# Gate and up projections of a SwiGLU FFN: from a folded norm to a plain normalised input, with the attention tables loaded in pieces

### What is the reference?

```python
def rms_norm(x, g):
    y = x * rsqrt(mean(x * x, axis=-1, keepdims=True) + EPS)
    return y * g

def adaln_input(h, mod, j, g):
    return rms_norm(h, g) * (1 + mod[:, :, 3 * j + 1]) + mod[:, :, 3 * j]

def swiglu(x, w_gu, w_down):
    gate, up = split(x @ w_gu, 2, axis=-1)
    return (silu(gate) * up) @ w_down

for i in range(2):                       # two layers
    m_ctx = silu(c_ctx) @ mod_w[i] + mod_b[i]
    m_lat = silu(c) @ mod_w[i] + mod_b[i]
    for each of the context tokens (128) and the latent tokens (256), with its own m:
        h += 0.5 * gate(m, 0) * swiglu(adaln_input(h, m, 0, norm_g[i, 0]), ffn1...)
        h += gate(m, 1) * mixer(adaln_input(h, m, 1, norm_g[i, 1]))    # attention, then gated MLP
        h += 0.5 * gate(m, 2) * swiglu(adaln_input(h, m, 2, norm_g[i, 2]), ffn2...)
```

### Which lines change?

In pairs 0 to 2 of an FFN everything is computed as before. Beside pairs 1 and 2 the kernel now also makes the plain input x2 = h x factor x (1 + scale) x gain + shift, four tiles of 128 features beside each pair: VectorE multiplies by the factor, ScalarE scales and shifts and copies the high part, VectorE subtracts for the low part. Pairs 3 to 10 multiply x2, 384 columns; ScalarE takes Silu straight from PSUM, and VectorE multiplies with up straight from PSUM. x2 lies in SBUF where the spare panel and the attention tables lie at other times, so the bias table is loaded in four pieces, and the other tables behind them, between the panels of the first down projection. The window mask is now part of the bias table in memory. Modulation blocks go from pairs 1 and 2 to later places; their number is the same.

```diff
@@ -48,12 +48,12 @@
 Q_END = 165
 
 
-MOD_GU = GU - 1
-MOD_DN = (8, 8, 8)
-MOD_IN, MOD_OUT, MOD_SG = 4, 2, 4
-MOD_AT = (8, 32, 50)
-MOD_M = MOD_AT[0] + MOD_GU + MOD_DN[0]
-MOD_V = MOD_AT[2] + MOD_GU + MOD_DN[2]
+MOD_AT = (8, 32, 48)
+MOD_FROM = (2, 3, 3)
+MOD_DN = (9, 8, 8)
+MOD_IN, MOD_OUT, MOD_SG, MOD_OUT1 = 4, 2, 6, 2
+MOD_M = 26
+MOD_V = 64
 
 NORM_OF = (0, 2, 3, 5)
@@ -146,6 +151,9 @@
             hi_x = sb("hi_x", [P, PW], F32R, scope=s)
             lo_x = sb("lo_x", [P, PW], F32R, scope=s)
         with ExitStack() as s:
+            x2_hi = sb("x2_hi", [P, KD, T], F32R, scope=s)
+            x2_lo = sb("x2_lo", [P, KD, T], F32R, scope=s)
+        with ExitStack() as s:
             bias = sb("bias", [P, 2, NH, NLAT], scope=s)
             vc_na = sb("vc_na", [P, NH * HD], scope=s)
             vc_g = sb("vc_g", [P, KVW], scope=s)
@@ -266,10 +276,10 @@
         dve_steps = [0]
 
 
-        def loop_pairs(f, eng, pair, straight=1, first=0):
-
-
-            block = lambda g: MOD_AT[f] + g - 1 if f < 3 and g else None
+        def loop_pairs(f, eng, pair, straight=3, first=0):
+
+
+            block = lambda g: MOD_AT[f] + g - MOD_FROM[f] if f < 3 and g >= MOD_FROM[f] else None
             for g in range(first, straight):
                 pair(g, 0, block(g))
...
@@ -350,9 +360,10 @@
                         mod_block(block + j0 - 2, 2 * i)
                 step(0, 0, False)
                 step(1, 0, False)
-                step(2, 0, blocks > 0)
-                spare()
-                steps_beside_blocks(sp, 3, max(0, blocks - 1), n, step)
+                for j, load in enumerate(between):
+                    step(2 + j, 0, j < blocks)
+                    load()
+                steps_beside_blocks(sp, 2 + len(between), max(0, blocks - len(between)), n, step)
 
             def spare_panel(f):
                 sp.dma_start(raw_x[:, :], panels[Q_END + f].rearrange("p n -> p n")).then_inc(spare_in, 16)
@@ -364,18 +375,20 @@
                         panel(up_panel(f, g0), ii)
                     if b is not None:
                         mod_block(b, ii)
-                    if f == 0 and g0 == 2:
-                        load_tables()
-
-                loop_pairs(f, sp, pair, straight=(3, 5, 1, 1)[f], first=1 if f == 0 else 0)
+
+                loop_pairs(f, sp, pair, first=1 if f == 0 else 0)
+
+            def load_bias(qt, half):
+                def load():
+                    sp.wait_ge(pe_done, down_panel(0))
+                    at = slice(NH // 2 * half, NH // 2 * half + NH // 2)
+                    sp.dma_start(bias[:, qt, at, :], na_bias[:, qt, at, :]).then_inc(bias_in, 16)
+                return load
 
...
             def load_tables():
-                sp.wait_ge(spare_pe, 1)
-                sp.dma_start(bias[:, :, :, :], na_bias).then_inc(bias_in, 16)
                 sp.dma_start(vc_na[:, :], cv_na[0, 0].rearrange("s h d -> s (h d)")).then_inc(tab_in, 16)
                 sp.dma_start(vc_g[:, :], cv_g[0, 0].rearrange("s h d -> s (h d)")).then_inc(tab_in, 16)
                 sp.dma_start(ropeT[:, :, :, :], rope.rearrange("c (a p) d -> p c a d", p=P)).then_inc(tab_in, 16)
-                sp.dma_start(maskT[:, :], mask).then_inc(tab_in, 16)
                 sp.dma_start(na_gain[:, :], na_gains).then_inc(tab_in, 16)
                 for n, g in enumerate((na_k_g, g_q_g, g_k_g)):
                     sp.dma_start(gain[:, n, :], g[0].rearrange("(o d) -> o d", o=1).to_broadcast([P, HD])).then_inc(tab_in, 16)
@@ -400,7 +413,8 @@
                     spare_panel(0)
 
             gate_up(0)
-            down(down_panel(0), GU, MOD_AT[0] + MOD_GU, MOD_DN[0])
+            down(down_panel(0), GU, mod_behind(0), MOD_DN[0],
+                 [load_bias(qt, half) for qt in range(2) for half in range(2)] + [load_tables])
             for g in range(9):
                 panel(Q_IN0 + g, 0)
                 if g == 2:
@@ -422,18 +436,18 @@
                 spare_panel(1)
 
             def spare_behind_down():
-                sp.wait_ge(spare_lo, 2)
+                sp.wait_ge(pe_done, down_panel(1))
                 spare_panel(2)
 
             def spare_behind_gate():
                 sp.wait_ge(mul_done, UPAIR + 8)
...
@@ -564,17 +578,36 @@
                     act.wait_ge(spare_pe, f)
                 nc.scalar.activation(hi_x[:, :], raw_x[:, :], ACT.Copy).then_inc(spare_hi, 1)
 
+            def shifted(f, k):
+
+                base = (NORM_OF[f] // 3 * NMOD + 3 * (NORM_OF[f] % 3)) * KD
+                act.wait_ge(x2_scaled, KD * f + k + 1)
+                for cond, cols in ((0, CTX), (1, LAT)):
+                    last = nc.scalar.activation(sq[:, k % 4, cols], sq[:, k % 4, cols], ACT.Identity,
+                                                bias=modT[:, base + k, cond:cond + 1], scale=aT[:, k, cond:cond + 1])
+                last.then_inc(x2_shifted, 1)
+                act.wait_ge(x2_shifted, KD * f + k + 1)
+                nc.scalar.activation(x2_hi[:, k, :], sq[:, k % 4, :], ACT.Copy).then_inc(x2h_done, 1)
+
             def ffn(f):
                 def pair(g0, ii, b):
                     done = PAIRS[f] + g0 + ii
                     split(gate_panel(f, g0 + 1) if g0 == 0 else gate_panel(f, g0) + 2, ii)
-                    act.wait_ge(gs_done, GU * f + g0 + ii + 1)
-                    for a in range(2):
-                        for cond, cols in ((0, CTX), (1, LAT)):
-                            last = nc.scalar.activation(tmp[:, a, cols], tmp[:, a, cols], ACT.Silu,
-                                                        bias=tmp[:, a, T + cond:T + cond + 1])
+                    if g0 < 3:
+                        act.wait_ge(gs_done, 3 * f + g0 + 1)
+                        for a in range(2):
+                            for cond, cols in ((0, CTX), (1, LAT)):
+                                last = nc.scalar.activation(tmp[:, a, cols], tmp[:, a, cols], ACT.Silu,
+                                                            bias=tmp[:, a, T + cond:T + cond + 1])
+                    else:
+                        act.wait_ge(pe_done, gate_panel(f, g0) + 1 + 2 * ii)
+                        act.wait_ge(actl_done, done)
+                        last = nc.scalar.activation(tmp[:, 0:2, 0:T], ps[:, gate_bank(g0):gate_bank(g0) + 2, 0:T], ACT.Silu)
                     last.then_inc(silu_done, 1)
                     split(up_panel(f, g0) + 2, ii)
+                    if g0 in (1, 2):
+                        for k in range(4 * g0 - 4, 4 * g0):
+                            shifted(f, k)
                     act.wait_ge(mul_done, done + 1)
                     nc.scalar.activation(act_hi[:, bass.ds(2 * g0 + 2 * ii, 2), :], tmp[:, 0:2, 0:T], ACT.Copy) \
                         .then_inc(acth_done, 1)
@@ -837,23 +870,24 @@
             def ffn(f):
                 def pair(g0, ii, b):
                     done = PAIRS[f] + g0 + ii
-                    turn = GU * f + g0 + ii
+                    turn = 3 * f + g0
+                    if g0 >= 3:
+                        plain_pair(g0, ii, b, done)
+                        return
                     if g0 == 0:
                         split(gate_panel(f, 1), 0)
                         factor(NORM_OF[f])
                     gate, up = ps[:, gate_bank(g0):gate_bank(g0) + 2, 0:XT], ps[:, up_bank(g0):up_bank(g0) + 2, 0:XT]
                     factors = sqsum[:, None, :].to_broadcast([P, 2, XT])
-                    dve.wait_ge(pe_done, gate_panel(f, g0) + 1 + 2 * ii)
+                    dve.wait_ge(pe_done, gate_panel(f, g0) + 1)
                     if f or g0:
                         dve.wait_ge(actl_done, done)
                     nc.vector.tensor_tensor(tmp[:, 0:2, :], gate, factors, ALU.mult).then_inc(gs_done, 1)
                     if g0:
-                        split(gate_panel(f, g0) + 2, ii)
-                    if b is not None:
-                        mod_sum(b, ii)
-                        mod_out(b, ii)
-                    if g0:
-                        dve.wait_ge(pe_done, up_panel(f, g0) + 1 + 2 * ii)
+                        split(gate_panel(f, g0) + 2, 0)
+                        for k in range(4 * g0 - 4, 4 * g0):
+                            nc.vector.tensor_tensor(sq[:, k % 4, :], h[:, k, :], sqsum[:, 0:T], ALU.mult).then_inc(x2_scaled, 1)
+                        dve.wait_ge(pe_done, up_panel(f, g0) + 1)
                     else:
                         dve.wait_ge(spare_pe, f + 1)
                     nc.vector.tensor_tensor(tmp[:, 2:4, :], up, factors, ALU.mult).then_inc(us_done, 1)
@@ -865,7 +899,32 @@
                                                                   tmp[:, 2 + a, T + cond:T + cond + 1], tmp[:, a, cols],
                                                                   ALU.add, ALU.mult)
                     last.then_inc(mul_done, 1)
+                    split(up_panel(f, g0) + 2, 0)
+                    if g0:
+                        for k in range(4 * g0 - 4, 4 * g0):
```

(105 more changed lines are left out.)

### Where does the old version spend its time?

How to read it: one execution, slowest core, us unless ns; L and a number is a source line. 1 busy time by engine, 2 the same in 40 slices (tenths; PEclk the granted TensorE clock), 3 DMA queues, 4 the chain that set the end, 5 groups by cost and what they waited for, 6 DMA issues and landing times.

```text
span 1588.4 us, 23570 instructions
## 1 busy us (share of the span) xinstructions
PE 1541.1 (97%) x9183; PEld 1511.4 (95%) x9183; DVE 1106.8 (70%) x1501; ACT 588.1 (37%) x814; POOL 71.5 (5%) x55
## 2 busy tenths in 40 slices
PE   6999999989989999999999999998999999999999
PEld 6899999989749999999999999998999999999999
DVE  6868787867887877878878788776654355454423
ACT  3333332254474433332343333226434244333321
POOL 2000000023100100000020000001000010000000
PEclk9999999989999999999999999998999999999999
DMA  9255555635223354565635545563623432333332
GB/s 384 96 215 208 188 198 199 239 114 186 81 70 135 122 207 174 177 232 212 225 111 204 189 165 204 214 236 111 234 81 132 152 113 106 117 122 132 119 119 93
DMA packets 49648, 262.72 MB, mean 165 GB/s; under 512 B 6704, under 2 KB 7984, under 8 KB 27568
## 3 DMA queue, kind: packets, MB, share of 16 engines
q1 hardware_dynamic: 49584, 261.82, 45.2%
HBM read 259.57 MB, written 2.23 MB: 165 GB/s over the span
## 4 chain that ended last, share of the span: by engine, by line
PE 87%; DVE 5%; issue 3%; ACT 2%; DMA 2%; SPq 1%; POOL 1%; DVEq 0%; ACTq 0%; POOLq 0%
PE ps L1132 25%; PE ps L1131 25%; PE ps L1133 25%; PE ps L1165 3%; PE ps L1166 2%; PE ps L1168 2%; DVE mprod L746 1%; DMA raw_x<-panels 1%; ACT w_hi L506 1%; PE ps L1351 1%; PE ps L1434 1%; DVE x_lo L809 1%; DVE w_lo L738 1%; DMA raw<-panels 1%; PE ps L1211 0%
## 5 line engine op out<-in xcount | busy, mean ns | idle before, releaser
L506 ACT ACTIVATE w_hi<-raw 128x2048 fp32r<-128x2048 f32 x165 | 316.2, 1917 | 662.3 <-PE ps L1133 521.8
L1131 PE MATMUL ps<-x_hi,w_hi 128*128 128x386 f32 (+1 forms) x1536 | 524.4, 341 | 12.7 <-DVE x_lo L809 8.5
L738 DVE TENSOR_TENSOR w_lo<-raw,w_hi 128x2048 fp32r<-128x2048 f32 x163 | 373.2, 2290 | 233.0 <-ACT w_hi L506 231.9
L1132 PE MATMUL ps<-x_lo,w_hi 128*128 128x386 f32 (+1 forms) x1536 | 523.2, 341 | 0.0
L1133 PE MATMUL ps<-x_hi,w_lo 128*128 128x386 f32 (+1 forms) x1536 | 521.8, 340 | 0.0
L746 DVE SCALAR_TENSOR_TENSOR mprod<-mraw,cB 128x1024 f32<-128x1024 f32 x256 | 313.1, 1223 | 7.4
L1131 PEld LDWEIGHTS ps<-x_hi,w_hi 128*128 128x128 f32 x1536 | 290.6, 189 | 15.9 <-issue 6.7
L1132 PEld LDWEIGHTS ps<-x_lo,w_hi 128*128 128x128 f32 x1536 | 291.5, 190 | 0.5
L1133 PEld LDWEIGHTS ps<-x_hi,w_lo 128*128 128x128 f32 x1536 | 290.7, 189 | 0.0
L1133 PE MATMUL ps<-act_hi,w_lo 128*128 (+1 forms) x832 | 279.6, 336 | 0.0
L1131 PE MATMUL ps<-act_hi,w_hi 128*128 (+1 forms) x832 | 279.6, 336 | 0.0
(11 more groups left out here) (142 smaller groups left out, 1107.7 us busy)
## 6 DMA issues: line engine op xcount, KB each, us to landing
raw<-panels SPq DMA_DIRECT2D x165, 1024.0 KB, 5.0
mraw<-mod_rows SPq DMA_DIRECT2D x128, 512.0 KB, 3.5
mshift<-mod_rows SPq DMA_DIRECT2D x8, 512.0 KB, 15.8
raw_x<-panels SPq DMA_DIRECT2D x4, 1024.0 KB, 5.3
mscale<-mod_scale SPq DMA_DIRECT2D x6, 512.0 KB, 12.5
bias<-na_bias SPq DMA_DIRECT2D x1, 2048.0 KB, 8.2
h<-x_in_t SPq DMA_DIRECT2D x1, 1536.0 KB, 11.2
out<-h SPq DMA_DIRECT2D x4, 384.0 KB, 2.6
```

Source lines behind the costliest of these rows:

```text
L506: nc.scalar.activation(w_hi[q0 % 2][:, :], raw[q0 % 2][:, :], ACT.Copy).then_inc(hi_done, 1)
L738: nc.vector.tensor_tensor(w_lo[q0 % 2][:, :], raw[q0 % 2][:, :], w_hi[q0 % 2][:, :].bitcast(F32), ALU.subtract).then_inc(lo_done, 1)
L1131: mm(out, w[0][:, cols], xs[0], start=start, stop=False)
L1132: mm(out, w[0][:, cols], xs[1], start=False, stop=False)
```

### How long did it take before?

| | |
|---|---|
| time before, median of 3 | 1591.44 us (1590.52 to 1593.1) |
| the profiled execution's own time | 1590.23 us |
| its span | 1588.4 us |
| TensorE matmul busy (PE) | 1541.1 us, 97% |
| VectorE busy (DVE) | 1106.8 us, 70% |
| ScalarE busy (ACT) | 588.1 us, 37% |
| GpSimd busy (POOL) | 71.5 us, 5% |
| mean granted TensorE clock | 0.989 |
| share of the DMA engines, main queue | 45.2% |
| line 1133, x_hi with w_lo, 386 columns | 1344 matmuls, mean 340 ns |
| line 1133, x_hi with w_lo, 384 columns | 192 matmuls, mean 339 ns |
| line 1133, act_hi with w_lo, 384 columns | 256 matmuls, mean 336 ns |

### What was expected?

TensorE was taken to bound the kernel: 1591.4 us, minus 11 saved, plus 33.6 of waits and 4 at half clock, gave 1618, rounded to 1617 us, with a range of 1608 to 1626.

### Faster or slower?

The kernel now needs 2.2% more time.

The changed kernel takes 1625.66 us (median of 4 runs, 1622.96 to 1627.78) against 1590.98 us (median of 4) of the kernel before: a ratio of 1.0218, 95% interval 1.0203 to 1.0233, or 34.7 us more. The profiled execution took 1622.96 us and its span is 1621.2 us, so the trace has 32.8 of them.

What follows compares the result with a forecast made beforehand.

Steps and rivals of the forecast that it cites:

- one wait per FFN: Ahead of gate 3, TensorE idles 8.4 us for split, four tiles and last x2_lo; four times, 33.6 us.
- the work moved on the engines beside the path costs nothing: Removed mask addition, moved modulation blocks and table loads lie beside TensorE on engines with slack; priced at zero.
- TensorE waits for nothing inside the gate/up pairs: TensorE, busy 97% of the span, has no waits in these pairs, so only its own time and new waits count.
- The term for the clock: After each idle stretch ahead of gate 3, half clock costs 0 to 2 us, about 4 us in all.
- The saving: In pairs 3 to 10, 3,072 matmuls on x2 save 3.75 ns each, 11.5 us in all.
- the plain panels run at the pace of the down panels: In pairs 3 to 10, x2 runs at act_hi's pace, 173.75 ns a matmul against 177.5 with x_hi.
- The other side: ScalarE's shifts of pair 2 finish beside up 2, so no stall and only the saving remains: 1580 us; faster had chance 0.04.

### Why was the prediction right, and where its sum was off?

The prediction was 1617 us with a range of 1608 to 1626, and slower with a chance of 0.94; the kernel takes 1625.7 us, 34.7 more than before. The direction and the cause were right. That the time still lay inside the range is in part luck: it is 0.3 us under the upper end, and 3.4 us that the prediction did not see worked in its favour, as told below.

The main cause of the loss is one wait per FFN. Pair 3's gate panel needs all eight tiles of the plain input, and ScalarE makes the last four only behind a panel split that must wait for TensorE to end the up panel of pair 2. The prediction put this at 8.4 us each, 33.6 in all: the split, the four tiles and the last low part. The trace shows four waits of 8.6 us, 34.3 in all. With ScalarE's shifts ahead of that split, and the low parts right behind them, the wait was 3.0 us and the kernel took 1603.1 us: 22.6 us less, for 4 x 5.6 us of wait. That its profiled execution took 1615.2 us, with longer waits for other panels and one FFN more at a slower pace, leaves the size of this match uncertain; the wait itself was 3.0 us in all four FFNs.

That the work moved on the engines beside the path costs nothing was right on balance. With the tables in pieces, the folded mask and the moved modulation blocks, but without the plain input, and with the blocks summed beside the gate's split as before, the kernel took 1588.9 us, a ratio of 0.9993 (0.998 to 1.0005). With the plain input read from pair 5, so that it is ready, it took 1589.5 us. But the step that TensorE waits for nothing inside the gate/up pairs was wrong for the first FFN. There the kernel before waited 3.4 us ahead of pair 3's gate panel, for a panel whose load SyncE had issued behind the tables' loads, and lost another 1.6 us at half clock. The moved loads and blocks took this away and gave most of it back: in the kernel of 1588.9 us, 1.0 us among the first FFN's down panels and 2.7 us between there and the second FFN.

The term for the clock was right in kind and too small: 4 us in all, while the four restarts cost 8.8 us. TensorE came back at a granted clock of 0.50, 1.2 GHz, and its matmuls started 320 ns apart for 3.1 to 5.7 us, against 173 to 177 ns at 2.4 GHz. The prediction took 0 to 2 us each time; the traces show 1.6 to 2.8. The Trainium skill (TensorE: Matmul & The Clock Gate, Part 1: The HAM clock gate) has the same two states, a clock of 1.2 GHz after idling and 2.4 GHz after sustained work; this trace agrees, with 0.50 and 1.00.

The saving was put at 11 us and came to less. That the plain panels run at the pace of the down panels held in three FFNs, 8.32 us a panel against 8.51 before, 3.0 us for each. In the second FFN all panels, the down panels too, ran at 8.48 us, a net loss of 1.3 us there. So 7.6 us came of it.

The prediction's three terms add 26.6 us (33.6 + 4 - 11); the trace's add 35.5 us (34.3 + 8.8 - 7.6), 8.9 us more. Against that stand 3.4 us that the prediction did not see: 1.8 us of waits for panels and 1.6 us at half clock that the kernel before had and the changed one has not. So 32.1 us are accounted for, where the profiled spans differ by 32.8. The medians differ by 34.7, as the profiled execution was the fastest of the four (1623.0 to 1627.8 us). Written out, the prediction's sum is 1618.0, or 1617.5 with the unrounded saving, so the 1617 stands a little under its own terms.

The other side, the shifts done beside the up panel of pair 2, was priced at 1580 us. It did not happen, since the split's wait for its slot stands ahead of the shifts in ScalarE's program. The run that took the wait away altogether had 1589.5 us, not 1580. It saved on 6 pairs per FFN, not 8, and one late modulation block in the first FFN cost a wait of 8.2 us and 1.5 us at half clock behind it: TensorE waited for a panel whose load stood in SyncE's queue behind that block's loads.

### What carries over to other kernels?

Work that an engine does for the next stage must stand in its program ahead of the first wait that the bottleneck releases only at the stage's end; slack in the engine's busy share does not help (ScalarE was 38% busy, and TensorE waited 34 us for what it made late). Price a wait of TensorE at its own length plus the restart at half clock, here 1.6 to 2.8 us each time behind 8.6 us of idling; behind 3.0 us of idling it came in three of four cases and cost 1.6 to 2.9 us. And where one queue issues all loads in order, moving the consumer of one load later delays every load behind it: without the plain input, the kernel took 1694.0 us with its modulation sums at the end of the pairs and 1588.9 us with them in the middle.

### What did the runs show of the hardware that was not expected?

A stretch of TensorE can have more than one pace at a granted clock of 1.00, which the clock line does not tell apart: the same 384-column panels took 8.32 us (173.3 ns a matmul) or 8.48 us (176.7 ns). At the faster pace the starts lie 173 or 174 ns apart, at the slower one 174 and 179 or 180 ns in turn. In the changed kernel the slower one held from the restart in the second FFN through its last down panel. In the kernel with a wait of 3.0 us it held in the third and fourth FFN and not in the first two. Both changed over after a stall of TensorE. A stall is not needed, though: with the plain input's rows 386 elements apart, and the down panels' operand 128 bytes further on, the down panels took 8.48 us in all four FFNs and the plain panels 8.43 us, in the last FFN too, within which TensorE did not stall. What decides it stays open.

At half clock a 384-column matmul starts every 320 ns, which is 384 columns at 1.2 GHz exactly; at full clock it starts every 173.3 ns, 13.3 ns over 384 columns at 2.4 GHz. The Trainium skill (TensorE: Matmul & The Clock Gate, "Wait — 56ns, not 53.3ns?" in Part 1) says the same of the cold clock and puts the warm one at the columns' time plus about 2.5 ns, 162.5 ns here as an estimate by that page. These fp32r matmuls, each with its own weights loaded, take 173.3, and the measurement decides.
